# Weights in pairs and value rows of 66 in a forgetting-attention branch

**Trace summary.** One profiled execution on the slowest core, in us unless ns is written; L12 is line 12 of the kernel. 1 busy time (PEld: TensorE's weight loads), 2 busy tenths in 40 slices (PEclk: granted clock), 3 DMA queues, 4 the chain that ended last, 5 costly groups with the idle time before them and its releaser, 6 DMA issues.

```text
span 1822.0 us, 40825 instructions; the slowest of 8 cores (1816.1 to 1822.0 us)
## 1 busy us (share of the span) xinstructions
PE 1599.5 (88%) x14652; PEld 901.4 (49%) x14652; DVE 834.4 (46%) x1654; ACT 973.3 (53%) x1542; POOL 194.4 (11%) x246
## 2 busy tenths in 40 slices
PE   5979999778788888787878788999999999899897
PEld 3545665645555555555545554444444444444343
DVE  1434544466676766757565652332340440540422
ACT  3435554178888989898979793332230330330311
POOL 3000002101111111101010101222100000000000
PEclk9989999869999999998989898999999999999898
DMA  9673334922323232323232368210365375374453
GB/s 175 139 173 91 94 105 76 145 33 50 50 50 56 44 67 37 61 37 61 37 61 37 55 165 236 70 47 0 99 190 175 104 205 154 123 196 121 134 151 108
DMA packets 150566, 182.63 MB, mean 100 GB/s; under 512 B 60313, under 2 KB 116385, under 8 KB 148163
## 3 DMA queue, kind: packets, MB, share of 16 engines
q1 hardware_dynamic: 129940, 130.46, 25.1%
q0 software_dynamic: 20432, 49.56, 16.9%
HBM read 195.40 MB, written 50.89 MB: 135 GB/s over the span
## 4 chain that ended last, share of the span: by engine, by line
PE 68%; ACT 13%; issue 7%; DVE 6%; DMA 3%; SPq 1%; DVEq 0%; ACTq 0%; POOL 0%; POOLq 0%
PE pair L982 67%; ACT arena L894 10%; ACT arena L907 2%; DVE arena L1446 2%; DMA arena<-xf 1%; DMA out<-arena 1%; PE pair L991 1%; SPq L672 1%; DMA arena<-ohc 1%; PE pair L1187 1%; PE pair L1222 0%; ACT arena L956 0%; DVE arena L1479 0%; DMA arena<-h_own 0%; DVE arena L1486 0%
## 5 line engine op out<-in xcount | busy, mean ns | idle before, releaser
L982 PE MATMUL pair<-arena 128*128 128x65 bf16 (+10 forms) x13936 | 1563.4, 273 | 185.8 <-ACT arena L894 90.5
L982 PEld LDWEIGHTS pair<-arena 128*128 128x128 bf16 (+2 forms) x13936 | 855.3, 101 | 866.2 <-issue 334.6
L894 ACT ACTIVATE arena<-pair 128x1024 bf16<-128x1024 f32 x634 | 615.9, 1035 | 89.2 <-PE pair L982 85.3
L928 ACT ACTIVATE arena<-pair 128x512 f32<-128x512 f32 x128 | 76.0, 597 | 311.1 <-PE pair L982 307.2
L1446 DVE TENSOR_TENSOR arena<-arena 128x520 bf16<-128x520 bf16 x272 | 188.1, 728 | 5.6 <-PE pair L982 3.6
L1615 DVE SCALAR_TENSOR_TENSOR arena<-pair,arena 128x512 bf16<-128x512 f32 x128 | 87.9, 689 | 118.5 <-ACT arena L928 118.5
L1585 DVE TENSOR_TENSOR arena<-pair,arena 128x512 f32<-128x512 f32 x32 | 20.6, 686 | 199.8 <-PE pair L982 199.8
L1598 DVE TENSOR_TENSOR arena<-pair,arena 128x512 f32<-128x512 f32 x32 | 22.1, 691 | 117.8 <-PE pair L982 117.8
L788 POOL DMA_DIRECT2D wf_bf<-wf x64 | 31.8, 498 | 348.1 <-ACT arena L894 338.8
L916 ACT ACTIVATE arena<-pair 128x512 f32<-128x512 f32 x32 | 19.1, 597 | 92.1 <-PE pair L982 92.0
L1486 DVE CAST arena<-arena 128x508 bf16<-128x508 f32 (+15 forms) x32 | 15.5, 484 | 100.4 <-ACT arena L907 100.4
(11 more groups left out here) (138 smaller groups left out, 804.9 us busy)
## 6 DMA issues: line engine op xcount, KB each, us to landing
arena<-wf_bf SPq DMA_DIRECT2D x256, 128.0 KB, 3.2
arena<-wf_bf SPq DMA_DIRECT2D x128, 256.0 KB, 4.4
arena<-xf SPq DMA_DIRECT2D x32, 512.0 KB, 4.7
wf_bf<-wf POOLq DMA_DIRECT2D x64, 256.0 KB, 4.0
arena<-xo SPq DMA_DIRECT2D x16, 512.0 KB, 5.5
out<-arena SPq DMA_DIRECT2D x16, 512.0 KB, 2.8
h_own<-arena POOLq DMA_DIRECT2D x8, 512.0 KB, 6.1
q_own<-arena POOLq DMA_DIRECT2D x8, 512.0 KB, 3.4
```

Of the source, the lines that this page charges most:

```text
L894: e.activation(Pts[n % 9], scores(u)[:, :], AF.Exp, scale=SCALE).then_inc(*e_ex.up(u))
L928: e.activation(sqr[n % 2], bank(2 + ffc % 4)[:, 0:512], AF.Square).then_inc(*g_sq.up(n))
L982: return e.matmul(o, lhsT, rhs, start=first, stop=last, skip_group_check=True)
```

**Timings so far.**

| what | value |
|---|---|
| median of 3 runs (lowest, highest) | 1830.59 us (1826.5, 1832.29) |
| span of the profiled execution, slowest of 8 cores | 1822.0 us |
| spans of the other cores | 1816.1 to 1821.9 us |
| mean granted TensorE clock, by core | 0.944 to 0.947 |
| busy: TensorE, ScalarE, VectorE, GpSimd | 1599.5, 973.3, 834.4, 194.4 us |
| busy of VectorE, 400 to 600, 600 to 800, 800 to 1000 us | 133.4, 144.8, 118.6 us |
| busy of ScalarE, the same three stretches | 176.2, 179.9, 174.1 us |
| busy of TensorE, the same three stretches | 164.9, 167.4, 162.2 us |

**Computes.**

```python
def fox_attention(q, k, v, f_logit, b_f):
    ...
    log_f = jax.nn.log_sigmoid(f_logit.astype(jnp.float32) + b_f.astype(jnp.float32))
    c = jnp.cumsum(log_f, axis=1).transpose(0, 2, 1)
    ...
    def block(args):                       # one block of 128 queries
        i, qi, ci = args
        qpos = i * Q_BLOCK + jnp.arange(Q_BLOCK)
        s = jnp.einsum('bhqd,bkhd->bhqk', qi, k).astype(jnp.float32) * SCALE
        s = s + ci[..., None] - c[:, :, None, :]
        p = masked_softmax(s, kpos[None, :] <= qpos[:, None])
        return jnp.einsum('bhqk,bkhd->bqhd', p.astype(v.dtype), v)
    ...

def reference(...):
    h = rms_norm(x, g_attn[l]); z = h @ w_in[l]
    ...
    o_fox = fox_attention(...)             # 8 heads of 64
    o_nsa = nsa_attention(...)             # compressed, selected and window branch
    merged = jax.nn.sigmoid(g_a) * (o_fox @ w_br_fox[l]) + jax.nn.sigmoid(g_b) * (o_nsa @ w_br_nsa[l])
    x = x + merged @ w_out[l]
    h = rms_norm(x, g_mlp[l])
    x = x + jnp.square(jax.nn.relu(h @ w_ff1[l])) @ w_ff2[l]
    return rms_norm(x, g_final)
```

**Patch.** The exponentials of the decay are written twice, side by side, so that `wgb` holds 32 x 8 x 2 values in place of 32 x 8. The value tiles `VF` and the weighted tiles `VPs` have rows of 66 elements in place of 65, with ones in both last columns. The multiply goes over 8 heads x 33 pairs x 2 elements, the weight repeated over the 33. The pv matmul reads 65 of the 66 columns. Some small constants share one allocation, and `sss` and `rstds` lie in another region, which makes room.

```diff
--- before.py
+++ after.py
@@ -331,14 +331,11 @@
     A0 = Alloc(0, ARENA_BYTES)
     identb = A0.get([128], BF16)
     mb = [A0.get([128], BF16) for _ in range(2)]
-    gat = A0.get([8], F32)
-    gml = A0.get([8], F32)
-    c01 = A0.get([2], F32)
-    EPS_AP = A0.get([1], F32)
-    ONE_AP = A0.get([1], F32)
+    small = A0.get([20], F32)
+    gat, gml, c01, EPS_AP, ONE_AP = small[:, 0:8], small[:, 8:16], small[:, 16:18], small[:, 18:19], small[:, 19:20]
     misc_end = A0.cur
     KF = A0.get([4, 4096], BF16)
-    VF = A0.get([32, 8, 65], BF16)
+    VF = A0.get([32, 8, 66], BF16)
     kf_end = A0.cur
     KS0 = A0.get([4096], BF16)
     KS1 = A0.get([4096], BF16)
@@ -381,8 +378,8 @@
     swp = AA.get([512], BF16)
     qst = AA.get([8, 256], BF16)
     xns = [AA.get([1024], BF16), xn1_]
-    sss = [AA.get([1], F32) for _ in range(2)]
-    rstds = [AA.get([1], F32) for _ in range(2)]
+    sss = [AW.get([1], F32) for _ in range(2)]
+    rstds = [AW.get([1], F32) for _ in range(2)]
     x_lo = AA.cur
     xts = [AA.get([1024], F32) for _ in range(2)]
 
@@ -416,8 +413,8 @@
     QF = [AE.get([4, 128], BF16) for _ in range(2)]
     QA = [AE.get([8, 128], BF16) for _ in range(2)]
     wgt = AE.get([32, 8], F32)
-    wgb = AE.get([32, 8], BF16)
-    VPs = [AE.get([8, 65], BF16) for _ in range(8)]
+    wgb = AE.get([32, 8, 2], BF16)
+    VPs = [AE.get([8, 66], BF16) for _ in range(8)]
     rl = AE.get([8], F32)
     coef = AE.get([8], F32)
     coefc = AE.get([8], F32)
@@ -884,7 +881,8 @@
                 e.wait_ge(*e_wg.at(g))
                 if g != SEQ[0]:
                     e.wait_ge(*e_vp.at((earlier(g), 2 * earlier(g) + 1)))
-                e.activation(wgb[:, 0:nj, :], wgt[:, 0:nj, :], AF.Exp).then_inc(*e_wx.up(g))
+                e.activation(wgb[:, 0:nj, :, :].rearrange("p j h w -> p (j h) w"),
+                             wgt[:, 0:nj, :].rearrange("p j (h o) -> p (j h) o", o=1).broadcast_to([128, nj * 8, 2]), AF.Exp).then_inc(*e_wx.up(g))
             elif kind == "exp":
                 u = s[1:4]
                 n = place[u]
@@ -1152,7 +1150,7 @@
                 for h in range(8):
                     if ti == 0 and h == 0 and (g, ph) != (SEQ[0], "fox"):
                         e.wait_ge(*e_fin.at(branch_before(g, ph)))
-                    V = VPs[j % 8][:, h, :] if ph == "fox" else (VW if ph == "win" else VS)[:, j, h // 4, :]
+                    V = VPs[j % 8][:, h, 0:65] if ph == "fox" else (VW if ph == "win" else VS)[:, j, h // 4, :]
                     c = (FOX_COL if ph == "fox" else NSA_COL)[h]
                     i_ = mm(e, bank(4 + h // 4)[:, (h % 4) * 65:(h % 4) * 65 + 65], Pt[:, c:c + 128], V, ti == 0 and h % 4 == 0, False)
                 i_.then_inc(*e_pv.up(u))
@@ -1327,7 +1325,7 @@
         v.memset(tbld[32:33, :], -BIG)
         v.wait_ge(*ld_t.at("ohc"))
         v.tensor_tensor(tbld[0:32, :], tblf[0:32, :], t31r[0:32, :], ALU.subtract).then_inc(*t_tbl.up())
-        v.memset(VF[:, :, :, 64:65], 1.0)
+        v.memset(VF[:, :, :, 64:66], 1.0)
         v.memset(VS[:, :, :, 64:65], 1.0)
         v.memset(VW[:, :, :, 64:65], 1.0)
         v.memset(VCA[:, :, :, :], 0.0)
@@ -1442,8 +1440,9 @@
                     v.wait_ge(*e_pv.at((g, "fox", j - 8)))
                 elif g != SEQ[0]:
                     v.wait_ge(*e_pv.at((earlier(g), "fox", 2 * earlier(g) + 1)))
-                wv = wgb[:, j, :].rearrange("p (h o) -> p h o", o=1).broadcast_to([128, 8, 65])
-                v.tensor_tensor(VPs[j % 8], VF[:, j, :, :], wv, ALU.mult).then_inc(*e_vp.up((g, j)))
+                wv = wgb[:, j, :, :].rearrange("p h (o w) -> p h o w", o=1).broadcast_to([128, 8, 33, 2])
+                v.tensor_tensor(VPs[j % 8].rearrange("p h (d w) -> p h d w", w=2), VF[:, j, :, :].rearrange("p h (d w) -> p h d w", w=2), wv,
+                                ALU.mult).then_inc(*e_vp.up((g, j)))
             elif kind == "pm":
                 u = s[1:4]
                 _, ph, j = u
```

**Forecast.** ScalarE and TensorE were taken to trade the lead in the attention loop, with VectorE not the bound. From 1830.6 us, minus 8 for the multiply, plus 2 for ScalarE, it forecast about 1824 us, range 1811 to 1833.

**Outcome.** New time over old: 0.9882, so faster.

The changed kernel takes 1808.58 us (median of 4 runs, 1806.43 to 1810.78), the kernel before 1829.51 us over its 4 runs; the ratio is 0.9882 with a 95% interval of 0.9865 to 0.9899, a gain of 1.2%. That is about three times what was forecast, and under the range. The profiled execution after took 1807.67 us, its slowest core's span is 1806.1 us (core 0), where it was 1822.0 us (core 7). In some executions of a kernel the cores of one die run slower, by up to 8%; all ratios leave these out, and where they would shift a median the time of the profiled execution is given in its place.

What follows compares the result with a forecast made beforehand.

Steps and rivals of the forecast that it cites:

- The multiply would run at the rate of the plain bf16 one: Attention loop, VectorE's weighting: 528 elements in 370 to 400 ns instead of 730, some 90 us of VectorE time over 272.
- ScalarE's added work, 1.8 us: ScalarE's paired exponential: 136 more elements on average, 16 times, at 0.8 ns each, costs 1.8 us.
- The multiply's part of the chain of waits: Attention loop: the multiply holds 31 us of 667; half, 15 us, could go, and about half of that, 8 us, was kept.
- 22 us of these: Attention loop, pv rows: TensorE's waits for VectorE come to about 22 us; no gain was put on them.
- VectorE is around 67% busy, so its busy time is not the bound: Attention loop: VectorE matters only by being in order, as branch ends and selection steps queue behind weightings.
- ScalarE and TensorE are close behind: Attention loop: the chain then moves to ScalarE's exponentials (23.2%) or TensorE (41.5%), which are as close.
- The discount: Attention loop: of the 15 us that could leave the chain, only about half, 8 us, was counted as gain.

**Why the prediction had the direction right and the size wrong.**

The main cause of the gain is that VectorE's multiply of the values by their decay weights holds its in-order queue 0.27 us less, 272 times, and for a part of these VectorE set the pace. With the weight read at a step of zero again, and all else of the change kept, the kernel took 1831.9 us against 1830.3 us of the kernel before beside it: the whole gain of 20.9 us was gone.

**The multiply would run at the rate of the plain bf16 one: right, a little optimistic.** Forecast 370 to 400 ns, measured 465 (median 426, shortest 360). Scaling 1024 elements in 711 ns down to 528 left out a part that doesn't scale. The shortest of each form shows it: 628 ns for 520 elements, 360 ns for 528, where halving alone gives about 319. What the queue gives up for each multiply, by the distances of the starts, is 0.27 us, where the prediction had 0.34: 73 us of VectorE's time over 272, not some 90. The Trainium skill, Vector Engine (DVE) Microarchitecture Reference, section 5.1 Performance modes, says that a two-source operation takes two 16-bit elements at a time if every operand's innermost step is 1 or -1 and its innermost count is over one, and that a single element read again and again as one of two sources ran at one element at a time; the 465 ns with the pair and 743 ns with the single weight agree.

**ScalarE's added work, 1.8 us: right in size for each element** (0.8 ns). In the kernel whose multiply reads the single weight again it is all that is left beside the longer rows, and the difference to before, 0.0008 +- 0.0017 of the time, can't tell it from nothing.

**The multiply's part of the chain of waits: mis-sized, and this is the step that failed.** The prediction took 31 us of chain time, let half of it go for the halved multiply, and then struck off half again because ScalarE and TensorE were as close, which left 8 us. The change gained 20.9 us. The multiply's part of the chain fell from 31 us to 5 us (0.8% of 667), by more than half. And the chain lost more than the multiply: followed in pieces of 50 us, all of VectorE's steps held 87 us of it before (core 7) and 35 and 48 us after (cores 0 and 7). The steps that queue behind the multiplies (the compressed branch's copies and sums, the ranking, the branch ends) came sooner, and TensorE's waits for VectorE fell from 35.7 to 18.7 us. The prediction named 22 us of these, those of the matmuls with the values alone, and put no gain on them. By which waits the gain reached the end is not shown step by step: with an unneeded addition behind the 129 multiplies that another multiply follows, those waits were 23.0 us on the slowest core, three quarters of the way to 18.7, and the kernel kept 0.6 of the gain.

**"VectorE is around 67% busy, so its busy time is not the bound": wrong for part of the loop.** It was full (busy 9.0 us or more) in 15 of 70 stretches of 10 us; in those looked at, weightings run together with the compressed branch and the ranking. In one of them a run of steps with six multiplies in it took 4.86 us before and 3.50 us after, most of the 1.6 us that the multiplies gave up. An unneeded addition of about 0.26 us on VectorE behind every multiply took the kernel back to 1831.1 us, though each multiply was as short as in the changed kernel. Behind 143 or the other 129 of the multiplies it took back about half, wherever it stood: 0.07 us for each addition, about a quarter of what it holds the queue (0.26 us). That this is near the share of full stretches before (15 of 70) may be chance: with either half of the additions only 5 of 70 stretches were full on the slowest core, in the changed kernel 1, and each addition still cost its quarter.

**ScalarE and TensorE are close behind: right, but they stop the gain only beyond the change.** With half of the multiply's elements left out the kernel took 0.9863 of the time before, and with seven eighths left out 0.9870, against 0.9882 of the change (0.9865 to 0.9899). The discount belonged to a still faster multiply, not to this one.

Left open: in the profiled execution after, six of eight cores show a granted clock of 0.93 to 0.95 in the loop, where all eight showed 0.90 or 0.91 before, and two show 0.91 still. Core 1 gained the most with it (the loop's end at 1118.0 before and 1086.0 us after), but the slowest cores are those whose clock did not rise, and they reached the loop's end 15 to 17 us earlier (core 0 at 1100.2 in place of 1114.9 us, core 4 at 1101.0 in place of 1118.0 us). So a part of the gain of the faster cores may lie in the clock; whether the shorter waits raised it was not tried. The slowest core, which sets the time, showed 0.91 before and after, and 0.91 with either half of the additions and with one head weighted. In the two kernels that fell back to the time of before it showed 0.88 (single weight) and 0.90 (addition behind every multiply), so a little of what these two lost may be the clock.

**What to carry to other kernels.**

An in-order engine with a mean of two thirds busy can be full in the stretches that matter: count its busy time in stretches as short as one step of the pipeline before calling it free. Its own part of the chain of waits, halved twice, priced the shorter instruction at 8 us where the kernel gained 20.9. An unneeded instruction added behind it asks more directly what holding the queue costs: in the changed kernel each 0.26 us so added cost 0.07 us. That price holds on one side only: shortening the multiply further gave nothing clear of noise. A bf16 operand that is repeated along the innermost dimension can be written twice and read as pairs; it pays only until other engines are as late: here the first 63 us of VectorE's busy time gave 20.9 us, and the next 37 and 59 us nothing clear of noise.

**What the runs showed of the hardware.**

- A repeat of a pair of bf16 values (2 elements at step one, then 33 times a step of zero) runs at about half the time of the single value: shortest 360 ns for 528 elements, and 0.34 us from start to start. The single value repeated 66 times takes 635 ns at the shortest.
- Consecutive multiplies overlap by 0.08 to 0.09 us: each lasts 0.69 us and starts 0.61 us after the last (0.43 and 0.34 us in the changed kernel). Sums of durations overstate what the queue is held. The Trainium skill, VectorE: DVE Perf Modes, section The TRN2 errata, tabulates 58 cycles at 0.96 GHz beside one cycle for each element or pair; worked out, that is an estimate of 602 ns for 520 elements and 335 ns for 264 pairs, and the distances of starts here, 0.61 and 0.34 us, agree; the durations, 0.69 and 0.43 us, are longer.
- On ScalarE, the largest of the exponentials that write each value twice took 642 ns where it took 437 ns before: 0.8 ns for each of the 256 more elements written, though the values are the same.
